# Norm of queries and keys: root and reciprocal on 128x6 values, spread and turned afterwards

## The edit

The sum is taken with the squares as the stationary operand and two columns of `ones` as the moving one, so that tokens come to lie on the partitions: three matmuls give 128x6 values (three blocks of 128 tokens, two heads). Root and reciprocal are taken on these. VectorE copies each value 64 times along its row (128x384), and TensorE transposes the three 128x128 blocks back to channels on the partitions, into the same bank of PSUM. The product reads the scale from there. The turn and the product come one unit later than the product did.

```diff
+    scales = Place(nc, "pr", 227552).sb("scales", [P, 2, 6])
...
         def v_turn(rd, c):
             bank_free(c)
-            pe.wait_ge(roots, 10 * (rd - NG) + 9 + c)
+            pe.wait_ge(normed, 10 * (rd - NG) + 9 + c)
...
             if m >= 2:
-                pe.wait_ge(roots, m - 1)
+                pe.wait_ge(normed, m - 1)
             else:
                 bank_free(m)
-            pe.matmul(turned[:, m % 2, 0:CH], ones[:], sq[:, m % 2, :], start=True, stop=True).then_inc(sums, 1)
+            heads = ones[:].rearrange("p (a c) -> p a c", a=2)[:, :, 0]
+            for j in range(3):
+                last = pe.matmul(turned[:, m % 2, 2 * j:2 * j + 2], sq[:, m % 2, j * P:(j + 1) * P], heads, start=True, stop=True)
+            last.then_inc(sums, 1)
+
+        def turn_scales(m):
+
+            pe.wait_ge(spread_out, m + 1)
+            for j in range(3):
+                last = pe.transpose(turned[:, m % 2, j * P:(j + 1) * P], rt[:, m % 2, j * P:(j + 1) * P], ident[:])
+            last.then_inc(scales_turned, 1)
...
-            if rd >= NG and 2 <= i < 8 and 10 * (rd - NG) < query_number(rd, i, c) <= 10 * (rd - NG + 1):
-                square_sums(query_number(rd, i, c) - 1)
+            if rd >= NG and 2 <= i < 8:
+                m, g = query_number(rd, i, c), rd - NG
+                if m >= 10 * g + 2:
+                    turn_scales(m - 2)
+                if 10 * g < m <= 10 * (g + 1):
+                    square_sums(m - 1)
...
             if m >= 2:
-                act.wait_ge(normed, m - 1)
-            act.activation(rt[:, m % 2, :], turned[:, m % 2, 0:CH], ACT.Sqrt, scale=1.0 / HD, bias=eps[:]).then_inc(roots, 1)
+                act.wait_ge(spread_out, m - 1)
+            act.activation(scales[:, m % 2, :], turned[:, m % 2, 0:6], ACT.Sqrt, scale=1.0 / HD, bias=eps[:]).then_inc(roots, 1)
...
         def finish(m):
-            dve.wait_ge(roots, m + 1)
-            dve.reciprocal(rt[:, m % 2, :], rt[:, m % 2, :]).then_inc(recips, 1)
-            dve.wait_ge(recips, m + 1)
+            dve.wait_ge(scales_turned, m + 1)
...
-            dve.scalar_tensor_tensor(oc[:, m % 2, :], qc[:, m % 3, :], gain, rt[:, m % 2, :], ALU.mult, ALU.mult).then_inc(normed, 1)
+            dve.scalar_tensor_tensor(oc[:, m % 2, :], qc[:, m % 3, :], gain, turned[:, m % 2, 0:CH], ALU.mult, ALU.mult).then_inc(normed, 1)
+
+        def spread(m):
+
+            dve.wait_ge(roots, m + 1)
+            dve.reciprocal(scales[:, m % 2, :], scales[:, m % 2, :]).then_inc(recips, 1)
+            dve.wait_ge(recips, m + 1)
+            if m >= 2:
+                dve.wait_ge(scales_turned, m - 1)
+            by = scales[:, m % 2, :].rearrange("p (a o) -> p a o", o=1).to_broadcast([P, 6, HD])
+            dve.tensor_copy(rt[:, m % 2, :].rearrange("p (a c) -> p a c", a=6), by).then_inc(spread_out, 1)
...
-            elif 10 * (rd - NG) < query_number(rd, i, c) <= 10 * (rd - NG + 1):
-                finish(query_number(rd, i, c) - 1)
+            else:
+                m, g = query_number(rd, i, c), rd - NG
+                if m >= 10 * g + 2:
+                    finish(m - 2)
+                if 10 * g < m <= 10 * (g + 1):
+                    spread(m - 1)
```

More of the change, by code:

```diff
@@ L423, in front @@
     squared, sums, roots, recips, normed = (r.sem(n) for n in ("squared", "sums", "roots", "recips", "normed"))
+    spread_out, scales_turned = r.sem("spread_out"), r.sem("scales_turned")
+    scales = Place(nc, "pr", 227552).sb("scales", [P, 2, 6])
     f = Room(nc, ctx, "fi")
```

## The program it belongs to

```python
def rms_norm(x, g):
    xf = x.astype(jnp.float32)
    y = xf * lax.rsqrt(jnp.mean(xf * xf, axis=-1, keepdims=True) + EPS)
    return (y * g.astype(jnp.float32)).astype(x.dtype)
...
    q = rms_norm(q.reshape(B, L, ATT_HEADS, HEAD_DIM), q_gain).astype(jnp.float32)
    k = rms_norm(k.reshape(B, L, KV_HEADS, HEAD_DIM), k_gain).astype(jnp.float32)
```

## The kernel as it stood

| | |
|---|---|
| median of 3 runs | 2771.34 us (2770.1 to 2775.53) |
| the profiled execution, its own time | 2772.28 us |
| its span | 2770.4 us |
| TensorE matmul (PE) busy | 2678.2 us (97%) |
| VectorE (DVE) busy | 2169.3 us (78%) |
| ScalarE (ACT) busy | 1370.5 us (49%) |
| GpSimd (POOL) busy | 1251.7 us (45%) |
| the 30 sums on TensorE start from / to | 457.9 / 843.2 us |

### Profiler output for the unedited kernel

One profiled execution on the slowest core, in us unless ns is written; L12 is line 12 of the kernel. 1 busy time (PEld: TensorE's weight loads), 2 busy tenths in 40 slices (PEclk: granted clock), 3 DMA queues, 4 the chain that ended last, 5 costly groups with the idle time before them and its releaser, 6 DMA issues.

```text
span 2770.4 us, 39378 instructions
## 1 busy us (share of the span) xinstructions
PE 2678.2 (97%) x13995; PEld 2427.7 (88%) x13995; DVE 2169.3 (78%) x2474; ACT 1370.5 (49%) x2333; POOL 1251.7 (45%) x1168
## 2 busy tenths in 40 slices
PE   8999899999998999999999999899999989999998
PEld 6888898888887888887999999899999989999997
DVE  6765566777667777776888888888888898888887
ACT  5564554545446777775444334434344353434342
POOL 3545211133211444456677764445555444443443
PEclk9999999999999999999999999999999999999999
DMA  7698988886698345444544443553433355323322
GB/s 235 210 305 254 306 252 245 265 232 203 196 288 208 112 129 155 125 124 145 174 138 141 141 122 96 181 161 115 116 113 108 91 176 165 90 88 92 92 88 88
DMA packets 464858, 454.42 MB, mean 164 GB/s; under 512 B 51854, under 2 KB 374030, under 8 KB 464375
## 3 DMA queue, kind: packets, MB, share of 16 engines
q1 hardware_dynamic: 435096, 371.54, 46.2%
q0 software_dynamic: 29568, 80.36, 8.9%
HBM read 329.63 MB, written 122.18 MB: 163 GB/s over the span
## 4 chain that ended last, share of the span: by engine, by line
PE 86%; DVE 6%; DMA 4%; issue 2%; ACT 1%; POOL 1%; SPq 0%; DVEq 0%; POOLq 0%; ACTq 0%
PE ff_banks L85 17%; PE ff_banks L86 17%; PE ff_banks L87 17%; PE pr_acc L85 4%; PE pr_acc L86 4%; PE pr_acc L87 4%; PE pr_gen L85 3%; PE pr_gen L87 3%; PE pr_gen L86 3%; PE am_mix L85 2%; PE am_mix L87 2%; PE am_mix L86 2%; PE am_turn L2164 2%; DMA xkeep_dram<-pr_xs 1%; PE am_acc L2178 1%
## 5 line engine op out<-in xcount | busy, mean ns | idle before, releaser
L3299 DVE TENSOR_TENSOR ff_h<-ff_h,ff_banks 128x1536 f32<-128x1536 f32 x231 | 402.7, 1743 | 5.7 <-PE ff_banks L87 5.2
L3135 ACT COPY ff_r<-ff_banks 128x384 f32<-128x384 f32 x198 | 94.9, 479 | 594.4 <-PE ff_banks L87 594.2
L3282 DVE TENSOR_TENSOR ff_dlo<-ff_dlo_raw,ff_dhi 128x512 fp32r<-128x512 f32 x231 | 211.9, 917 | 174.5 <-ACT ff_dhi L3165 174.4
L85 PE MATMUL ff_banks<-ff_xhi,ff_ghi 128*128 128x384 f32 x924 | 314.2, 340 | 13.9 <-DVE ff_silu L3259 8.1
L85 PE MATMUL pr_acc<-pr_xhi,pr_whi 128*128 128x386 f32 (+1 forms) x864 | 304.0, 352 | 11.1 <-DVE pr_xlo L1525 11.1
L87 PE MATMUL ff_banks<-ff_xhi,ff_glo 128*128 128x384 f32 x924 | 312.1, 338 | 0.0
L86 PE MATMUL ff_banks<-ff_xlo,ff_ghi 128*128 128x384 f32 x924 | 311.7, 337 | 0.0
L85 PE MATMUL ff_banks<-ff_xhi,ff_uhi 128*128 128x384 f32 x924 | 310.9, 336 | 0.7 <-ACT ff_r L3135 0.6
L86 PE MATMUL ff_banks<-ff_xlo,ff_uhi 128*128 128x384 f32 x924 | 310.6, 336 | 0.0
L87 PE MATMUL ff_banks<-ff_xhi,ff_ulo 128*128 128x384 f32 x924 | 310.0, 335 | 0.0
L2983 POOL TENSOR_TENSOR ff_act<-ff_act,ff_silu 128x384 f32<-128x384 f32 x99 | 116.5, 1177 | 420.0 <-issue 235.8
(11 more groups left out here) (320 smaller groups left out, 6926.5 us busy)
## 6 DMA issues: line engine op xcount, KB each, us to landing
ff_glo_raw<-w_gate_up SPq DMA_DIRECT2D x132, 256.0 KB, 3.0
ff_ulo_raw<-w_gate_up SPq DMA_DIRECT2D x132, 256.0 KB, 2.9
ff_dlo_raw<-dsum_dram SPq DMA_DIRECT2D x132, 256.0 KB, 2.7
pr_raw<-w_in SPq DMA_DIRECT2D x108, 256.0 KB, 6.2
ff_dlo_raw<-w_down SPq DMA_DIRECT2D x99, 256.0 KB, 2.6
f_dram<-fi_out POOLq DMA_DIRECT2D x32, 512.0 KB, 5.1
fs_a<-f_dram SPq DMA_DIRECT2D x32, 512.0 KB, 8.2
pr_xs<-x SPq DMA_DIRECT2D x18, 512.0 KB, 6.7
```

Of the source, the lines that this page charges most:

```text
L85: pe.matmul(out, still[0], moving[0], start=start, stop=False, skip_group_check=goes_on)
L3135: act.copy(kept[n][:], bank(X)).then_inc(copied, 1)
L3282: dve.tensor_tensor(dlo[d_slot(n)][:], din[d_slot(n)][:], dhi[d_slot(n)][:].bitcast(F32), ALU.subtract).then_inc(d_low, 1)
L3299: dve.tensor_tensor(to, to, lowered_all(k), ALU.add).then_inc(added, 1)
```

## Expected

TensorE was taken to bound the kernel: per chunk 0.51 (narrow sums) + 0.33 (turn) - 0.65 (old sum) = +0.19 us, times 30 is +5.7 us. On 2771.3 that gives 2777 us, range 2772 to 2784.

## Measured

New time over old: 1.0040, so close to no change.

| | before | after |
|---|---|---|
| median | 2772.55 us (2770.1 to 2775.53, 4 runs) | 2783.02 us (2780.12 to 2785.96, 4 runs) |
| ratio | | 1.0040, 95% interval 1.0027 to 1.0052 |
| span of the profiled execution | 2770.4 us | 2781.8 us |
| TensorE busy | 2678.2 us | 2685.2 us |
| VectorE busy | 2169.3 us | 2113.7 us |

The kernel became slower by 10.5 us, though VectorE works 55.6 us less and ScalarE 9.9 us less.

A forecast was written before the change was run, and what follows sets the result against it.

The forecast's parts named there:

- TensorE sets the pace: Where the change acts: TensorE busy for all of 480 to 530 and 660 to 730 us, at full granted clock.
- VectorE's saved time sets no end: The 30 wide reciprocals, 76.6 us on VectorE: it idled 51.9 us just before them, so saving their time shortens nothing.
- the turn holds the path 0.33 us: Three added 128x128 transposes per chunk on TensorE: 0.33 us on the path, as read from V's transposes.
- The new semaphore hops have room: The turn comes over 6 us after the sum; root, small reciprocal and copy need only 3 to 4 us.
- six narrow passes take about 0.51 us in place of 0.65: The sum on TensorE, per chunk: about 0.51 us, from four later narrow passes at 0.34, replacing the wide sum's 0.65.
- a rival with another cause: Switching between turn and sum on TensorE, each with its own waits: another 0.2 us per chunk, about 2783 us.
- The rival on the lower side: TensorE's few microseconds of waits at round changes absorb the added work, and narrow passes cost less: about 2771 us.

## Afterwards

### Why the prediction was right in direction and range, and where its sum was short

The prediction was 2777 us (range 2772 to 2784), from 2771.3 + 30 x 0.19; the measured time was 2783.02 us, 10.5 us above the kernel before where 5.7 us had been forecast, and 0.98 us under the end of the range. **The main cause is the turn: three 128x128 transposes a chunk on TensorE, which has no time to spare there. The cheaper sum that was to pay for part of it did not come.** Without the transposes, all else as changed, the kernel took 2773.1 us (ratio to before 1.0011, 1.0000 to 1.0021); with the transposes and the old wide sum it took 2783.87 us (1.0045, 1.0030 to 1.0061). In the traces the pitch of a chunk in the first round is 6.29 us before, 6.31 without the turn, 6.61 with it.

Point by point:

- "TensorE sets the pace" held. In the stretches 480 to 530 and 660 to 730 us it is busy all the time before and after. From 440 to 865 us its waits came to 9.1 us before and 10.4 us after (6.4 + 2.5 + 0.5 + 0.5 + 0.5), 1.3 us more of the 11.4 us by which the profiled span grew, so the lost time is almost all work, not waiting.
- That VectorE's saved time sets no end held. With root and reciprocal on six columns and nothing added on TensorE the kernel took 2771.25 us against 2770.67 us before (ratio 0.9999, 0.9987 to 1.0011). The wide reciprocal was the costliest instruction of this stage on VectorE (2553 ns, 30 times) and lay behind enough slack to cost nothing.
- That the turn holds the path 0.33 us held to the hundredth: the chain shows three transposes for 0.33 us, in the first round as in the others. Taking them out gave back 0.30 us a chunk (6.61 - 6.31), 9 us in 30 chunks.
- "The new semaphore hops have room" held. In the first round the spreading copy ended 0.95 us behind the narrow sums (478.09 to 479.04), and the turn that needs it began at 483.80. Products wait for the turn on VectorE (70.4 us of idle time), but with the product one unit late, as in the change, and the turn taken out the kernel was back within 2.4 us of before.
- That six narrow passes take about 0.51 us in place of 0.65 is the step that failed: the sum was to become 0.14 us a chunk cheaper and became no cheaper. The passes took 0.56 us, and the first wide matmul behind them was held up by another 0.10 us: 0.66 against 0.65 us. The mechanism was right, the term was too small by 0.15 us a chunk, 4.5 us in 30, which is nearly all of the difference of 4.8 us.
- The upper end of the range came from a rival with another cause: 0.2 us a chunk, about 2783 us in all, for switching between the turn and the sum with their waits. Its size came true and its cause did not: no wait of TensorE at the turn or the sum shows, and the extra lies in the narrow passes and the matmul behind them. So that the range held is in part luck. The rival on the lower side, in which the waits at the round changes absorb the work, fell: those waits grew.

The estimate had been read from four narrow passes (of one column) in a later stage, which hold the path for 0.34 us, and scaled up in proportion. But six hold it for 0.56 us: two passes more cost 0.22 us, 0.11 each and not 0.085. The chain's row of a narrow group leaves out some 0.10 us, and the next row shows all of it where a wide matmul follows (0.28 in place of 0.18 us) and half where transposes do. With the sum put ahead of the turn, the turn behind the narrow passes takes 0.39 in place of 0.33 us. In the later stage of the kernel before it can be seen too: four transposes of one line (L2164) hold the path longer behind those four passes than elsewhere (chain, start us, us; the second row is the one behind them):

```profile
987.44 0.44 PE am_turn L2164 x4
...
994.88 0.49 PE am_turn L2164 x4
```

What a narrow pass costs can be read in the timeline of the changed kernel, where loads of stationary tiles (PEld) have rows of their own (start us, us, engine, line):

```profile
476.86 0.43 PEld L1039 LDWEIGHTS pr_turned<-pr_ident,pr_rt 128*128 128x128 f32 x3
477.26 0.75 PEld L1032 LDWEIGHTS pr_turned<-pr_ones,pr_sq 128*128 128x128 f32 x6
477.92 0.19 PEld L85 LDWEIGHTS pr_acc<-pr_xhi,pr_whi 128*128 128x128 f32 x1
478.04 0.19 PEld L86 LDWEIGHTS pr_acc<-pr_xlo,pr_whi 128*128 128x128 f32 x1
```

```profile
477.04 0.49 PE L1039 MATMUL pr_turned<-pr_ident,pr_rt 128*128 128x128 f32 x3
477.36 0.73 PE L1032 MATMUL pr_turned<-pr_ones,pr_sq 128*128 128x2 f32 x6
477.95 0.42 PE L85 MATMUL pr_acc<-pr_xhi,pr_whi 128*128 128x386 f32 x1
478.21 0.34 PE L86 MATMUL pr_acc<-pr_xlo,pr_whi 128*128 128x386 f32 x1
```

The six loads take 0.75 us from the first start to the last end, and one of them 0.19 us, so they start (0.75 - 0.19) / 5 = 0.112 us apart. The wide matmul's load starts another 0.10 us later (477.92), the one after that 0.12 us later (478.04). Six tiles at 0.112 us are 0.67 us, close to the 0.66 us of the chain; the turn's 0.33 us are 0.11 us for each of its three tiles. So a new 128x128 tile came every 0.11 us here, whether 2 or 128 columns were streamed against it. Under a wide matmul the load is hidden: the first transpose's tile starts at 476.86, 0.18 us ahead of its matmul (477.04), while the wide matmul before it runs.

The same price stood in the trace of the kernel before, in the loads of the four narrow passes:

```profile
994.27 0.53 PEld L2218 LDWEIGHTS am_score<-am_ones,am_sq 128*128 128x128 f32 x4
```

They start (0.53 - 0.19) / 3 = 0.113 us apart. Six at that spacing are 0.68 us, and 0.68 + 0.33 - 0.65 is about +0.36 us a chunk: an estimate from these rows of about 11 us in 30 chunks, where 10.5 us were measured. This reading fits the chains of all the runs; that the loads set the pace, and nothing else in a narrow pass, was not isolated by a run.

The Trainium skill ("TensorE: Matmul & The Clock Gate", section "Back-to-back issue gap") says that in a stream of load and matmul pairs the spacing is set by both operations. The trace agrees: the loads of the two-column passes started 0.112 us apart, though a pass has almost no columns to stream. In its section "LDWEIGHTS (loading the stationary operand)" the same page of the Trainium skill puts a load down to its column count alone, by a formula that gives an estimate of 107 ns for 128 columns. The trace agrees within 5% where the spacing of the loads is meant (112 ns); the record of a single load is longer, 187 to 193 ns.

What stays open is small: the kernel without the turn lies between nothing and 0.2% above before. Its chain explains 0.02 us a chunk in the first round and 0.05 us in the second (10.434 against 10.380 us), 0.6 to 1.6 us in 30 chunks; the rest of the 2.4 us between the medians is within the interval.

### What to carry to other kernels

Where one engine is busy all the time, price a change by what it adds to that engine alone: 56 us less of busy time on an engine with slack bought nothing here, and 0.33 us more on the busy one came back thirty times. On TensorE, swapping the operands so that only two columns stream saved no time here, where six passes needed six 128x128 stationary tiles (0.66 us against 0.65). When a price is read from another place in the trace, read what stands behind it too, since a cost can sit in the next instruction's row; and price a group of short passes by the spacing of their loads, not by scaling a row of the chain in proportion.

### What was not expected of the hardware

- Full-precision passes of 2 columns with a new stationary tile each cost 0.66 / 6 = 0.11 us, with what trails them, and one pass of 384 columns 0.65 / 2 = 0.325 us: 192 times the columns for 3 times the time. Three 128-column transposes took 0.33 us, the same 0.11 us each.
- Behind the narrow passes the chain gives the next wide matmul 0.10 to 0.11 us more, whichever it was: 0.28 in place of 0.18 us with 386 columns (first round), and 0.34 in place of 0.23 us with 512 columns (second round). The chain of the changed kernel in the second round:

```profile
660.25 0.56 PE pr_turned L1032 x6
660.81 0.34 PE pr_gen L85
661.15 0.23 PE pr_gen L86
```

- On VectorE the spreading copy of 6 values to 128x384 took 363 ns, a seventh of the 2553 ns of a reciprocal over 128x384, and the 128x6 reciprocal 191 ns. Per column written the wide reciprocal took 6.6 ns and the copy 0.9 ns.
